# Expert windows with their results added in a pass of their own, a joined router, and one more weight buffer, in a state-space block with mixture of experts followed by two sparse-attention layers

## The chip, the cores and the metric

One core of a Trainium2 chip runs the whole program in one launch. The metric is the device time of that launch in microseconds (us); the median of three runs is compared. The times below that come from the trace count from the start of the profiled span.

## The reference, cut to what matters

512 tokens of width 1024, all in float32. A first block mixes the tokens (convolution and state-space branches), then sends each token to two of 64 experts; two attention layers follow. The part around the change:

```python
# n2 = rmsnorm(h) * (1 + scale) + shift                       512 x 1024
gp = softmax(n2 @ w_grp + b_grp); g_p, g_idx = top_k(gp, 1)     # 8 groups
el = (n2 @ w_er + b_er).reshape(t, 8, 8)                        # 8 experts in each group
ep = softmax(el of the chosen group); e_p, e_loc = top_k(ep, 2)
weights = g_p * e_p / sum(e_p)
for e in 64 experts:                                            # the rows that chose e
    y = (silu(x @ w1[e]) * (x @ w3[e])) @ w2[e]                 # w1, w3: 1024 x 512, w2: 512 x 1024
    out[rows of e] += weights * y
h = h + g2 * out
h = rmsnorm(h, final_g)                                         # then two attention layers
q, k, v, ... = split(rms_norm(h, norm_g) @ w_in)
```

## The kernel before

Activations lie transposed, `xT[:, c, :]` for c = 0 to 7: 128 features by 512 tokens each. The engines' programs are written out by hand, in an order of their own, and meet only in counting semaphores: `pe.wait_ge(S("added"), v)` holds TensorE's queue, and all that is behind it, until `added` has reached v. TensorE is PE in the rows, VectorE DVE, ScalarE ACT, GpSimd POOL, SyncE SP. `TAIL`, `S` and `ring` are large SBUF areas in which many tiles lie, so the rows often name the area and not the tile.

**Router** (`dve_moe`, `pe_moe`, `act_moe`, `dve_router_weights`). The last three of ten output pairs of the mixer (`combine(p)`, p = 7 to 9 and the one after) finish `xT` two features at a time. Between them DVE adds up squares for the norm (`norm_add`), prepares router constants, and computes the rotary angles for the attention layers (`first_angles`, `reduced_angles`). Then come logits, norm, the top choices, counts for each expert (`CNT`), places in a sorted list (`PS[:, 2]`), and a table `TAB` in SBUF: for each expert its first window and its number of windows. A window is 32 rows of one expert. There are 65 windows here: expert 0 has two, the others one each.

**Weights** (`sp_moe`). SP loads w1, w3 and w2 of an expert, 2048 KB each, into one of two sets of three buffers: even experts use the `ring`, odd ones `S`. The first two experts are loaded ahead; each later load waits until the expert two before has used its buffer (`h_mm` for w1 and w3, `y_part` for w2).

**One window on PE** (w of 65; lines are of the profile). It multiplies the gathered rows by w1 and w3 (64 matmul instructions, the first group after the weights' waits, L2228 with `ring` or `S`), gathers the rows of the next window (`gather`, L2228 on `TAIL`, 32 instructions), turns the hidden rows (L525), **adds the rows of window w-1, first half** (`add_rows(0)`, `32*128` matmuls of 512 columns into banks 4 to 7), multiplies by w2 (32 instructions), turns the gathered rows (`gather_turn`, L478), and adds the second half of window w-1 (`add_rows(1)`) into the same four banks. Each of these four matmuls waits until DVE has taken the first half's sum out of its bank (`added`). Two loads of a register from `TAB` and the branches of the loops lead to the next window.

**One window on ACT and DVE.** ACT takes silu (`HS`, L582), copies the gathered rows (`XG`, L584) and copies the result into `YO` (L587), after `rows_mm` has told that the old `YO` is used up. DVE multiplies the halves (`HR`, L720), copies the turned rows (`HT`, L722), adds four of the eight pieces to `xT` (L729), adds the shift to the next rows (`XW`, L699), adds the other four pieces, builds the scatter matrix `G` of this window (L736, L739), and picks the rows of the window after next (L667, L669, L670). After the loop the rows of the last window are added in eight matmuls over all banks (`last_rows`, L747), then squares, root and the first products of the attention layer follow (`pe_second`, `dve_second`).

Of the kernel before, what the change touches and what calls it, by code (L numbers as in the profile page):

```python
# [46 lines left out]
CREDITED = ("h_mm", "ht_ready", "hts_ready", "yo_act", "y_part", "merged")  # L47
ADDED = 17
LAYER_STEPS = 206
ENTRY_ORDER = (0, 2, 4, 6, 1, 3, 5, 7)  # L50
ENTRY_BANK = (7, 0, 1, 2, 3, 4, 5, 6)
# [7 lines left out]
for _kinds in (  # L59
# [3 lines left out]
    (("mod_ready", 1), ("dt_sum", 1), ("ad_ready", 1), ("mod_rest", 1), ("wrg_ready", 1), ("angles_ready", 1), ("rcol_ready", 1), ("gmax_ready", 1), ("ediff_ready", 1), ("cnt_ready", 1), ("windows_ready", 1), ("pos_ready", 1), ("tab_ready", 1), ("spans_ready", 1), ("route_done", 1), ("rows_ready", 1)),  # L63
# [16 lines left out]
R_BIAS, R_LOGITS, R_TOKENS, R_SIGMA, R_COUNT, R_POS, R_TABLE, R_SPANS, R_PLACES, R_ROWS, R_WEIGHTS = range(1, 12)  # L80
# [14 lines left out]
def build(nc, a, out):  # L95

    ctx = ExitStack()
    with ctx:
# [241 lines left out]
        PP, SELP = v3(TAIL[:, 6912:7168], NEXP), XG.rearrange("p (t e g) -> p t e g", t=NT, g=NGRP)  # L340
# [30 lines left out]
        def sp_moe(sp):  # L371
            def load(b, j, e):
                w = [a["w1"], a["w3"], a["w2"]][j][0]
                if j == 2:
                    src = w[bass.ds(e, 1)].rearrange("o (h p i) n -> (o p) h (i n)", p=P, i=2)
                    dst = v3(expert_slot(b, j), 2 * D)
# [20 lines left out]
            with sp.Fori(1, NEXP // 2) as m:  # L397
                for b in range(2):
# [5 lines left out]
                    sp.wait_ge(S("y_part"), CREDIT + end)  # L404
                    load(b, 2, e)
            sp_second(sp)

        def pool_moe(pool):
            pool.wait_ge(S("mix2_ready"), KD)
            pool.wait_ge(S("fp"), 7 * (SSMP + 7))  # L410
            pool.wait_ge(S("vector_milestone"), AFTER["mod_rest"] + 1)
            pool.dma_start(shift_d.rearrange("(c p) -> p c", p=P), MOD[:, 24:32], allow_slow_non_contiguous=True) \
                .then_inc(S("shift_moved"), 16)
            pool.wait_ge(S("shift_moved"), 16)
            pool.dma_start(SHIFT, shift_d.rearrange("(p c) -> p c", c=KD)).then_inc(S("shift_moved"), 16)
            pool_masks(pool)
            pool.iota(IOI, [[1, NWMAX]], base=0, channel_multiplier=0).then_inc(S("iota_ready"), 1)
            for k in range(KD):
                pool.wait_ge(S("h_ready"), k + 1)
                pool.tensor_scalar(nT[:, k, :], xT[:, k, :], MOD[:, 32 + k:33 + k], None, ALU.mult).then_inc(S("n2_ready"), 1)  # L420

            pool_second(pool)

        def pe_moe(pe, mm, stats, n2_turn):
# [27 lines left out]
            nw = NWC[0:NEXP, 0:1].to_broadcast([NEXP, P])  # L452
            for t in range(NT):
                m = place(PS[:, 2, NEXP * t:NEXP * t + NEXP], tot, above[0:NEXP, 0:NEXP], False, t == NT - 1)
            m.then_inc(S("router_product"), 1)
            for n, (l, r_) in enumerate(((tot, above), (nw, ident), (nw, above))):
                m = mm(PS[:, 3, NEXP * n:NEXP * n + NEXP], l, r_[0:NEXP, 0:NEXP], True, True)
# [4 lines left out]
            def spread(columns, bank):  # L462

                for k in range(TOPK):
                    for t in range(NT):
                        m = mm(PS[:, bank + k, P * t:P * t + P], columns[:, k, t:t + 1].to_broadcast([P, P]), ident[:, :], True, True)
                m.then_inc(S("router_product"), 1)
# [8 lines left out]
            def gather_turn():  # L476
                for i in range(2):
                    m = pe.transpose(PS[:, 1, 2 * P + P * i:3 * P + P * i], XG[:, P * i:P * i + P], ident[:, :])  # L478
# [2632 lines left out]
```

## Time and profile before

| | us |
|---|---|
| median of the three runs | 3031.75 |
| lowest, highest | 3026.54, 3033.24 |
| the profiled execution's own time | 3041.79 |
| its span | 3033.4 |
| PE busy, share of the span | 2777.4, 92% |
| DVE busy | 1802.8, 59% |
| ACT, POOL busy | 737.6, 634.6 |
| mean granted clock of TensorE | 0.945 |
| read from memory | 580.34 MB |

The granted clock is a share of full speed: 1 is 2.4 GHz, 0.5 is 1.2 GHz. A share of busy time is a mean over stages with different limits: up to about 906 us the mixer and router run, to about 1850 us the experts, then the two attention layers.

### The profile page before, as it was taken

The numbers are of one execution on the slowest core, as the hardware profiler recorded it, in microseconds if no ns is written. First come the engines' busy times: TensorE is split into PE (matmuls) and PEld (weight loads), VectorE is DVE, ScalarE is ACT, GpSimd is POOL, SyncE is SP. The second block draws the span as 40 slices with busy tenths as digits, with TensorE's granted clock in tenths as the row PEclk, the third lists the DMA queues.
The fourth block names the chain that finished last, engine by engine and source line by source line (L and its number), as shares of the span: only waits on it lengthen the run. The fifth ranks groups of instructions, "written<-read, shape, count | busy, mean of one in ns | idle before, by whom it ended". The sixth has DMA issues, their size and how long they took to land.

```text
span 3033.4 us, 47999 instructions
## 1 busy us (share of the span) xinstructions
PE 2777.4 (92%) x18387; PEld 1738.3 (57%) x18388; DVE 1802.8 (59%) x3165; ACT 737.6 (24%) x1394; POOL 634.6 (21%) x624
## 2 busy tenths in 40 slices
PE   7997999999988888888888878999899999998999
PEld 3444444677864444444444444766568877755687
DVE  3557599528566666666666667843564548246544
ACT  3118002102121111111111112313453113144420
POOL 1006001324420000000000003220165441203642
PEclk9999999999989899888888989999999999999999
DMA  8347221233428999999999995321003222200030
GB/s 230 112 156 260 83 83 56 83 128 122 146 84 351 426 427 427 425 426 427 426 426 427 426 425 207 110 84 56 1 2 111 84 86 99 84 28 1 28 111 28
DMA packets 126421, 584.16 MB, mean 193 GB/s; under 512 B 8756, under 2 KB 27796, under 8 KB 92516
## 3 DMA queue, kind: packets, MB, share of 16 engines
q1 hardware_dynamic: 124064, 581.58, 48.2%
q0 software_dynamic: 480, 0.39, 0.7%
q8 instruction: 74, 1.21, 0.2%
q10 hardware_dynamic: 1764, 0.66, 0.1%
q14 instruction: 39, 0.32, 0.0%
HBM read 580.34 MB, written 2.27 MB: 192 GB/s over the span
## 4 chain that ended last, share of the span: by engine, by line
PE 67%; DMA 22%; DVE 8%; issue 2%; ACT 1%; SPq 0%; POOL 0%; DVEq 0%; ACTq 0%; POOLq 0%
PE PS L2228 33%; PE PS L1973 24%; DMA S<-in_w 20%; PE PS L1041 8%; PE PS L1290 1%; DVE TAIL L1712 1%; DVE RSTD L1668 1%; DMA ring<-in_w_ada 1%; SPq L381 0%; DVE S L1755 0%; DVE tri L2855 0%; DVE xT L729 0%; DMA ring<-decay_rows 0%; DVE PS L1851 0%; DVE S L3030 0%
## 5 line engine op out<-in xcount | busy, mean ns | idle before, releaser
L2228 PE MATMUL PS<-nT,ring 128*128 128x512 f32 x1248 | 546.4, 595 | 4.7 <-DMA ring<-in_w_in 3.3
L729 DVE SCALAR_TENSOR_TENSOR xT<-PS,MOD,xT 128x512 f32<-128x512 f32 x520 | 354.4, 744 | 122.2 <-PE PS L2228 122.2
L2228 PEld LDWEIGHTS PS<-nT,ring 128*128 128x128 f32 x1248 | 235.3, 191 | 288.9 <-issue 282.3
L2228 PE MATMUL PS<-TAIL 128*32 128x256 f32 (+2 forms) x3224 | 341.0, 467 | 19.1 <-DVE TAIL L670 9.9
L2228 PE MATMUL PS<-ring,TAIL 128*32 128x256 f32 (+1 forms) x3296 | 250.1, 453 | 70.9 <-DMA ring<-in_w 62.8
L2228 PE MATMUL PS<-S,TAIL 128*32 128x256 f32 x3072 | 218.9, 440 | 66.0 <-DMA S<-in_w 59.0
L2228 PEld LDWEIGHTS PS<-ring,TAIL 128*32 128x32 f32 (+1 forms) x3296 | 133.3, 128 | 207.3 <-issue 165.4
L2228 PEld LDWEIGHTS PS<-S,TAIL 128*32 128x32 f32 x3072 | 117.2, 123 | 186.8 <-issue 124.2
L2228 PEld LDWEIGHTS PS<-TAIL 128*32 128x32 f32 (+2 forms) x3224 | 152.5, 136 | 109.0 <-issue 24.3
L969 POOL TENSOR_SCALAR nT<-xT,AD 128x512 f32<-128x512 f32 x4 | 6.2, 1563 | 979.1 <-DVE xT L747 979.1
L2031 DVE TENSOR_TENSOR TAIL<-PAIR,PS 128x256 f32<-128x256 f32 x46 | 19.4, 421 | 279.6 <-PE PS L1973 279.5
L2971 DVE SCALAR_TENSOR_TENSOR S<-S,COL 128x512 f32<-128x512 f32 x240 | 170.9, 782 | 0.0
L1973 PE MATMUL PS<-S 128*128 128x256 f32 x712 | 165.1, 379 | 0.0
L1973 PE MATMUL PS<-S,ring 128*128 128x256 f32 x696 | 164.6, 381 | 0.0
L1973 PEld LDWEIGHTS PS<-S 128*128 128x128 f32 x712 | 135.3, 190 | 18.3
L1973 PEld LDWEIGHTS PS<-S,ring 128*128 128x128 f32 x696 | 130.6, 190 | 22.7 <-issue 5.4
L1032 POOL TENSOR_SCALAR TAIL<-TAIL,DT 128x128 f32<-128x128 f32 (+3 forms) x128 | 76.5, 607 | 310.7 <-DVE TAIL L1856 310.2
L2009 POOL TENSOR_TENSOR S<-ring 128x512 f32<-128x512 f32 (+1 forms) x49 | 56.0, 1143 | 400.6 <-PE PS L1973 276.5
L1973 PE MATMUL PS<-nT,ring 128*128 128x256 f32 x528 | 131.1, 393 | 9.1 <-ACT PAIR L2020 8.3
L1973 PE MATMUL PS<-S,TAIL 128*128 128x256 f32 x512 | 118.5, 384 | 4.5 <-DVE S L2988 4.5
L1973 PEld LDWEIGHTS PS<-nT,ring 128*128 128x128 f32 x528 | 103.0, 196 | 29.2 <-ACT PAIR L2020 9.5
L1973 PEld LDWEIGHTS PS<-S,TAIL 128*128 128x128 f32 x512 | 98.9, 193 | 18.7 <-issue 4.9
(485 smaller groups left out, 4240.3 us busy)
## 6 DMA issues: line engine op xcount, KB each, us to landing
ring<-in_w SPq DMA_DIRECT2D x96, 2048.0 KB, 22.3
S<-in_w SPq DMA_DIRECT2D x96, 2048.0 KB, 22.5
ring<-in_w_in SPq DMA_DIRECT2D x40, 2048.0 KB, 7.9
ring<-in_w_ada SPq DMA_DIRECT2D x12, 2048.0 KB, 10.1
TAIL<-decay_rows SPq DMA_DIRECT2D x20, 640.0 KB, 5.4
ring<-in_w_ssm_out SPq DMA_DIRECT2D x4, 2048.0 KB, 7.9
ring<-in_cmp_w SPq DMA_DIRECT2D x4, 2048.0 KB, 8.2
ring<-in_w_out SPq DMA_DIRECT2D x4, 2048.0 KB, 7.7
```

The costliest lines, as they stand in the source:

```text
L729: dve.scalar_tensor_tensor(out=xT[:, c, :], in0=PS[:, 4 + t, :], scalar=MOD[:, 40 + c:41 + c], in1=xT[:, c, :], op0=ALU.mult, op1=ALU.add) ...
L969: pool.tensor_scalar(nT[:, k, :], xT[:, k, :], entry_gain(L, k), None, ALU.mult) \
L1032: pool.tensor_scalar(PB[:, u % 4, b, 0:n], PB[:, u % 4, b, 0:n], RS[:, u % 4, b:b + 1], GT[:, t, g0:g0 + 1], ALU.mult, ALU.mult).then_inc( ...
L1041: return pe.matmul(o, l, r, start=start, stop=stop, skip_group_check=True)
L1290: m = pe.transpose(PS[:, 4 + b, P * j:P * j + P], PB[:, u % 4, b, P * j:P * j + P], ident[:, :])
L1668: ln(dve.reciprocal(RSTD[:, 0:cols_], RSTD[:, 0:cols_]))
L1712: ln(dve.tensor_tensor(tmp[to], src[of], sin[of], ALU.mult))
L1973: m = pe.matmul(to, lhs[:, i, :], rhs[:, i, :], start=start and i == 0, stop=False, skip_group_check=True)
L2009: pool.tensor_tensor(s_[0], a21, a22, ALU.add).then_inc(S("matrix_sum"), 1)
L2031: ln(dve.tensor_tensor(u_, PAIR1, PS[:, zb, 0:THALF], ALU.add))
L2228: return pe.matmul(o, l, r, start=start, stop=stop)
L2971: dve.scalar_tensor_tensor(out=VB[:, c, :], in0=UB[:, c, k:k + T], scalar=w_, in1=VB[:, c, :], op0=ALU.mult, op1=ALU.add) \
```

## The change

What it does, in the order of the program:

- Angles: `first_angles` moves ahead by one output pair, `reduced_angles` too, and its second half becomes `shifted_angles`. POOL makes its index row (`iota`) before a small transfer of the shift instead of after it; the second half of that transfer moves behind four of POOL's eight scalings.
- Router: loops over four token tiles become single wide instructions; the products for the places go from 20 calls to 5; the weights' columns are spread ahead of the first gather; two of the squares of the norm go to PE directly.
- Weights: w2 of expert 2 goes to `nT`, loaded as soon as the table is there; all even experts from 2 on use `nT` for w2.
- Windows: `add_rows` of window w comes after w2's product of the same window w, both halves one behind the other. DVE's loop turns with it. There is no special pass after the loop.
- Entry to the attention layers: queries are computed between the squares, the last squares are added by DVE first; six of eight column sums go from POOL to DVE; the squares and scaling of the final norm move some twenty products later.

```diff
-R_BIAS, R_LOGITS, R_TOKENS, R_SIGMA, R_COUNT, R_POS, R_TABLE, R_SPANS, R_PLACES, R_ROWS, R_WEIGHTS = range(1, 12)
+R_BIAS, R_LOGITS, R_TOKENS, R_SIGMA, R_COUNT, R_POS, R_TABLE, R_SPANS, R_WEIGHTS, R_PLACES, R_ROWS = range(1, 12)
...
             sp.wait_ge(S("vector_milestone"), AFTER["tab_ready"] + 1)
-            with sp.Fori(1, NEXP // 2) as m:
+            sp.wait_ge(S("transposed"), AFTER["n2_turned"] + KD)
+            load(0, 2, 2, True)
+
+            def next_pair(m, first=False):
                 for b in range(2):
...
+                    if b or not first:
+                        sp.wait_ge(S("y_part"), CREDIT + end)
+                        load(b, 2, e, b == 0)
...
-            for t in range(NT):
-                o = PS[:, 2, NEXP * t:NEXP * t + NEXP]
-                place(o, above[:, :], CNT[:, t, :], t == 0)
-                for s_ in range(t):
-                    place(o, ones[:, :], CNT[:, s_, :], False)
+            places = PS[:, 2, 0:NT * NEXP]
+            place(places, above[:, :], CNT.rearrange("p t e -> p (t e)"), True)
+            for t in range(1, NT):
+                place(v3(places, NEXP)[:, t:, :], ones[:, :], CNT[:, 0:NT - t, :], False)
...
-            def add_rows(half, banks, sem=None):
+            def add_rows(half, w):
 
                 for t in range(4):
-                    pe.wait_ge(*banks[t])
+                    pe.wait_ge(S("added"), 8 * w + 4 * half + ADDED - 3 + t)
                     m = mm(PS[:, 4 + t, :], YO[WIN * t:WIN * t + WIN, P * half:P * half + P], G[WIN * t:WIN * t + WIN, :], True, True)
                 m.then_inc(S("rows_mm"), 1)
...
-                        pe.wait_ge(S("yo_act"), CREDIT + w)
-                        pe.wait_ge(S("scatter_ready"), w + 1)
-                        add_rows(0, [(S("added"), 8 * w + ADDED - 3 + t) for t in range(4)])
...
+                pe.wait_ge(S("xg_copied"), w + 2)
+                gather_turn()
+
+                pe.wait_ge(S("hts_ready"), CREDIT + w + 1)
+                expert_landed(pe, b, 2, m_)
+                pe.wait_ge(S("yo_act"), CREDIT + w)
+                for j in range(4):
+                    for t in range(4):
+                        m = mm(PS[WIN * t:WIN * t + WIN, 2, 0:256], HT[:, j, :], w2[:, j, 256 * t:256 * t + 256], j == 0, j == 3)
+                m.then_inc(S("y_part"), 1)
+
+                pe.wait_ge(S("yo_act"), CREDIT + w + 1)
+                pe.wait_ge(S("scatter_ready"), w + 1)
+                add_rows(0, w)
+                add_rows(1, w)
...
                 act.wait_ge(S("y_part"), CREDIT + w + 1)
-                act.wait_ge(S("rows_mm"), 2 * w + 2)
                 act.activation(YO, PS[:, 2, 0:256], ACT.Copy).then_inc(S("yo_act"), 1)
...
-            dve.wait_ge(S("added"), 8 * total + ADDED)
-            for i, c in enumerate(ENTRY_ORDER):
-                dve.wait_ge(S("last_rows"), i + 1)
...
-                if p == 8:
-                    first_angles(dve, link)
-                if p == 9:
-                    reduced_angles(dve, link)
...
+                if p == 7:
+                    dve_router_weights(dve, link, 0)
+                    first_angles(dve, link)
+                if p == 8:
+                    dve_router_weights(dve, link, 3)
+                    reduced_angles(dve, link)
+                if p == 9:
+                    shifted_angles(dve, link)
```

One window on PE, for an odd expert, before. `S` is the area of its weights, `TAIL` holds the rows, `YO` and `G`; the row with `xg_copied,picked` begins the gather, that with `32x256 ... x15` behind `hts_ready` is w2's product, the `128x512` rows are `add_rows`:

```order
L2228 MATMUL PS<-S,TAIL 32x256 [waits row1_landed,row0_landed]
...
L2228 MATMUL PS<-TAIL 32x256 [waits xg_copied,picked]
...
L525 MATMUL PS<-ident,TAIL 128x128 [waits ht_ready]
L484 ISA [waits scatter_ready,yo_act]
L2228 MATMUL PS<-TAIL 128x512 [waits added]
...
L2228 MATMUL PS<-S,TAIL 32x256 [waits row2_landed,hts_ready]
L2228 MATMUL PS<-S,TAIL 32x256 x15
L478 MATMUL PS<-ident,TAIL 128x128 [waits xg_copied]
L478 MATMUL PS<-ident,TAIL 128x128
```

The same place in the changed program:

```order
L2283 MATMUL PS<-S,TAIL 32x256 [waits row1_landed,row0_landed]
...
L2283 MATMUL PS<-TAIL 32x256 [waits xg_copied,picked]
...
L523 MATMUL PS<-ident,TAIL 128x128 [waits ht_ready]
L481 MATMUL PS<-ident,TAIL 128x128 [waits xg_copied]
...
L2283 MATMUL PS<-S,TAIL 32x256 [waits yo_act,row2_landed,hts_ready]
L2283 MATMUL PS<-S,TAIL 32x256 x15
L487 ISA [waits scatter_ready,yo_act]
L2283 MATMUL PS<-TAIL 128x512 [waits added]
L487 REGISTER_ALU
```

The four additions of the first half stood ahead of w2's product and the four of the second half at the end; now all eight stand behind w2's product, and their wait on `yo_act` is for the copy of that very product.

DVE's loop over the windows, before (HR, HT, four additions, XW, four additions, scatter matrix, picks):

```order
L720 TENSOR_TENSOR TAIL<-TAIL,PS 128x128 [waits hs_ready]
L722 COPY TAIL<-PS 128x128 [waits ht_turned]
...
L728 ISA [waits rows_mm]
L729 SCALAR_TENSOR_TENSOR xT<-PS,MOD,xT 128x512 [waits added]
...
L699 TENSOR_TENSOR TAIL<-PS,AD 128x2x4x32 [waits gather_turned]
...
L728 REGISTER_ALU [waits rows_mm]
...
L736 SCALAR_TENSOR_TENSOR TAIL<-TAIL 128x1024
L739 TENSOR_TENSOR TAIL<-TAIL 128x512 [waits scatter_step]
```

And in the changed program, from the loop's branch on:

```order
L746 ISA [waits rows_mm]
L735 SCALAR_TENSOR_TENSOR xT<-PS,MOD,xT 128x512 [waits added]
...
L746 REGISTER_ALU [waits rows_mm]
...
L719 TENSOR_TENSOR TAIL<-TAIL,PS 128x128 [waits hs_ready]
L721 COPY TAIL<-PS 128x128 [waits ht_turned]
...
L699 TENSOR_TENSOR TAIL<-PS,AD 128x2x4x32 [waits gather_turned]
...
L726 SCALAR_TENSOR_TENSOR TAIL<-TAIL 128x1024
L729 TENSOR_TENSOR TAIL<-TAIL 128x512 [waits scatter_step]
```

All eight additions of a window now stand at the head of a turn, ahead of the next window's HR; its scatter matrix stands directly behind its XW.

## Rows read from the trace of the kernel before

**Rows 1.** Busy time by stretch: early windows, then later windows

```profile
core 0: us, PE busy (x) PEld busy (x) DVE busy (x) ACT busy (x) POOL busy (x), PEclk, DMA share, GB/s
932.00:986.90 54.90, 47.46 (x588) 24.30 (x588) 37.33 (x69) 9.21 (x17) 0.00 (x0) 0.94 1.01 422
1112.40:1850.00 737.60, 615.87 (x7350) 313.48 (x7350) 468.05 (x851) 116.54 (x201) 0.00 (x0) 0.88 1.01 426
```

**Rows 2.** Waits in the experts' stretch (total us, times, longest)

```profile
PE PS L2228 <- DMA ring<-in_w: 62.8, 26, 3.8
PE PS L2228 <- DMA S<-in_w: 59.0, 26, 3.8
```

**Rows 3.** Timeline: first matmuls of four windows, first load that waited

```profile
906.44 3.87 PE L2228 MATMUL PS<-ring,TAIL 128*32 128x256 f32 x64 [0.28 <-issue]
...
921.46 7.62 SPq L381 DMA_DIRECT2D ring<-in_w  x3
...
945.77 5.45 PE L2228 MATMUL PS<-ring,TAIL 128*32 128x256 f32 x64 [1.57 <-issue]
...
1820.89 5.24 PE L2228 MATMUL PS<-ring,TAIL 128*32 128x256 f32 x64 [1.91 <-DMA ring<-in_w]
...
1835.65 3.85 PE L2228 MATMUL PS<-S,TAIL 128*32 128x256 f32 x64 [2.40 <-DMA S<-in_w]
```

**Rows 4.** Timeline of one early window, and DVE's additions before it

```profile
954.44 2.73 DVE L729 SCALAR_TENSOR_TENSOR xT<-PS,MOD,xT 128x512 f32<-128x512 f32 x4 [0.91 <-PE PS L2228]
...
959.50 3.85 PE L2228 MATMUL PS<-S,TAIL 128*32 128x256 f32 x64 [1.16 <-issue]
961.11 1.28 DVE L736 SCALAR_TENSOR_TENSOR TAIL<-TAIL 128x1024 f32<-128x1024 f32 x1
962.42 0.69 DVE L739 TENSOR_TENSOR TAIL<-TAIL 128x512 f32<-128x512 f32 x1
...
964.39 1.93 PE L2228 MATMUL PS<-TAIL 128*32 128x256 f32 x32 [1.04 <-DVE TAIL L670]
...
966.39 0.38 ACT L584 ACTIVATE TAIL<-PS 128x256 f32<-128x256 f32 x1 [2.69 <-PE PS L2228]
966.51 1.14 PE L2228 MATMUL PS<-TAIL 32*128 32x512 f32 x8
...
967.58 1.93 PE L2228 MATMUL PS<-S,TAIL 128*32 128x256 f32 x32
967.81 2.73 DVE L729 SCALAR_TENSOR_TENSOR xT<-PS,MOD,xT 128x512 f32<-128x512 f32 x4 [0.91 <-PE PS L2228]
969.44 0.44 PE L478 MATMUL PS<-ident,TAIL 128*128 128x128 f32 x2
969.81 1.90 PE L2228 MATMUL PS<-TAIL 32*128 32x512 f32 x8
970.46 0.41 DVE L699 TENSOR_TENSOR TAIL<-PS,AD 128x256 f32<-128x256 f32 x1
971.75 0.38 ACT L587 ACTIVATE TAIL<-PS 128x256 f32<-128x256 f32 x1 [4.98 <-PE PS L2228]
...
973.28 5.42 PE L2228 MATMUL PS<-ring,TAIL 128*32 128x256 f32 x64 [1.57 <-issue]
```

**Rows 5.** Timeline of the router: waits of DVE, PE and ACT

```profile
850.20 0.65 DVE L610 CAST S<-S 128x128 f32<-128x128 int32 x1 [9.32 <-POOL S L417]
...
858.49 3.34 PE L1973 MATMUL PS<-TAIL,ring 128*128 128x256 f32 x8 [3.88 <-ACT PAIR L2020]
...
876.38 0.69 ACT L2593 ACTIVATE RSTD<-PS,EPSC 128x512 f32<-128x512 f32 x1 [1.95 <-issue]
...
895.18 0.42 DVE L659 TENSOR_TENSOR TAIL<-TAIL,PS 128x256 f32<-128x256 f32 x1 [5.75 <-PE PS L439]
```

**Rows 6.** Timeline after the last window: last additions, squares, first products

```profile
1853.64 5.36 DVE L747 SCALAR_TENSOR_TENSOR xT<-PS,MOD,xT 128x512 f32<-128x512 f32 x8 [1.03 <-PE PS L2228]
...
1855.20 8.07 PE L2228 MATMUL PS<-SQ,ones 128*128 128x512 f32 x16 [0.21 <-ACT SQ L593]
...
1863.11 27.63 PE L2228 MATMUL PS<-nT,ring 128*128 128x512 f32 x64
```

More of the change, by code:

```diff
@@ L403, in sp_moe @@
                     load(b, 1, e)
[L404 to L405 removed]
+                    if b or not first:
+                        sp.wait_ge(S("y_part"), CREDIT + end)
+                        load(b, 2, e, b == 0)
+            next_pair(1, True)
+            with sp.Fori(2, NEXP // 2) as m:
+                next_pair(m)
             sp_second(sp)
@@ new lines, in expert @@
+            def expert(m_, b, spare):
+                e = 2 * m_ + b
+                nwin = table(pe, ROW_NWIN, e, 1, T // WIN)
+                before = table(pe, ROW_BEFORE, e, 0, MAXW)
+                w13 = expert_pair(b)
+                w2 = v3(nT_[:, :] if spare else expert_slot(b, 2), D)
+                with pe.Fori(0, nwin) as i:
+                    window(b, m_, before + i, w13, w2)
+            expert(0, 0, False)
+            expert(0, 1, False)
+            with pe.Fori(1, NEXP // 2) as m_:
+                expert(m_, 0, True)
+                expert(m_, 1, False)
@@ new lines, in dve_moe @@
+            total = table(dve, ROW_END, NEXP - 1, NEXP, MAXW)
+            halves(0)
+            dve.wait_ge(S("added"), ADDED)
+            scatter(0, RID[:, 0:1], SPANS[:, 0, 2:3])
+            with dve.Fori(0, total - 1) as v:
+                for half in range(2):
+                    dve.wait_ge(S("rows_mm"), CREDIT + 2 * v + 1 + half)
+                    for t in range(4):
+                        dve.wait_ge(S("added"), 8 * v + 4 * half + t + ADDED - 7)
+                        add(2 * t + half, t, "added")
+                halves(v + 1)
+                scatter(v + 1, RID[:, bass.ds(v + 1, 1)], SPANS[:, 0, bass.ds(v + 3, 1)])
@@ new lines, in dve_moe @@
+            dve.wait_ge(S("rows_mm"), 2 * total + CREDIT - 1)
+            for t in range(4):
+                dve.wait_ge(S("added"), 8 * total + t + ADDED - 15)
+                add(2 * t, t, "added")
+                dve.wait_ge(S("added"), 8 * total + t + ADDED - 7)
+                dve.memset(SPARE[:, 2:3], 0.0).then_inc(S("h2_ready"), 1)
+            dve.wait_ge(S("rows_mm"), 2 * total + CREDIT)
+            for t in range(4):
+                add(2 * t + 1, t, "h2_ready")
+            squares = both_square(4)
@@ L749, in dve_moe @@
+            dve.wait_ge(S("square_ready"), SQ_BOTH + 6)
+            dve.tensor_tensor(squares, squares, both_square(5), ALU.add).then_inc(S("square_folded"), 1)
+            for i in (6, 7):
+                dve.wait_ge(S("square_ready"), SQ_BOTH + i + 1)
+                dve.wait_ge(S("square_folded"), i - 5)
+                dve.tensor_tensor(squares, squares, both_square(i), ALU.add).then_inc(S("square_folded"), 1)
             rstd()
@@ L1504, in act_second @@
                     evac(SBV[:, t, :])
+                    if L == 0 and t < 2:
+                        act.wait_ge(S("kcd_ready"), L + 1)
+                        for k in range(4 * t, 4 * t + 4):
+                            norm_square(act, SQ_FIN, k, xT[:, k, :])
                 proj_first(5)
@@ L1773, in dve_second @@
                         ln(i_)
+                if L == 0:
+                    for i in range(1, KD):
+                        norm_add(dve, SQ_FIN, i)
                 for q in range(5, PRJ):
                     proj_combine(q)
+                    if L == 0 and q == 5:
+                        final_norm()
                 def softplus(h):
```

312 lines of the change are left out of this document (149 added, 163 removed).

## Prediction

> **What bounds the kernel now.** I read the busy time by stretch first. In the experts' stretch the DMA engines are busy all the time, share 1.01 at 426 GB/s [rows 1]. An expert's three matrices are 3 x 2048 KB = 6.29 MB, which at 426 GB/s is 14.77 us. The distance of two windows late in the loop is just that, 1835.65 - 1820.89 = 14.76, and PE's last wait before each of them is for the weights [rows 3]. The list of waits has 26 + 26 such waits, 121.8 us in all [rows 2]. So from about the fifteenth window on the loads are the bound.
>
> That is not so in the early windows. There the distance is 959.50 - 945.77 = 13.73 and 973.28 - 959.50 = 13.78, and what ended the idle time before them is "issue", not a landing [rows 3, 4]. Those 13.75 us are what PE, ACT and DVE need for one window when no weight is late. The margin below the loads is 14.76 - 13.75 = 1.0 us. This is the number on which the case turns: whatever adds more than 1.0 us to the chain of one window makes the chain the bound, and it is paid some 60 times.
>
> The chain of an early window is read from the timeline [rows 4]. First products at 959.50, gather at 964.39 (it waited 1.04 for DVE's picks), first half of the rows of the window before at 966.51, then two things side by side: w2's product on PE, 967.58 to 969.51, and DVE's four additions, 967.81 to 970.54. The second half's matmuls (969.81, stretched to 1.90 us) wait for those additions one by one, since both halves use the same four banks. From the end of the additions to the next window's first product it is 973.28 - 970.54 = 2.74, and for the window before 959.50 - (954.44 + 2.73) = 2.33: the last matmul, the loops' branches and two register loads. Mean 2.5.
>
> **The change, part by part.**
>
> *The windows.* `add_rows` now takes the result of the same window. What was side by side becomes a row: gather, turn, w2's product, copy to `YO`, first half, four additions, second half, next window. From the start g of the gather, by durations and gaps of [rows 4]:
> - g + 2.4: the gathered rows are copied (964.39 to 966.39 + 0.38), g + 2.5 the turn starts, g + 2.85 w2's product (the turn holds PE 969.81 - 969.44 = 0.37).
> - g + 4.8 the product ends (1.93), g + 5.2 `YO` is copied (0.38 and two hand-overs).
> - The scatter matrix is ready a little later: turn's end g + 2.9, XW 0.41, L736 1.28, L739 0.69 with gaps of 0.03 to 0.1, g + 5.45. With the wait passed, first matmul of the first half at g + 5.55.
> - Additions begin 967.81 - 966.51 = 1.30 later, and I add 0.2 for register steps that now stand between these matmuls: g + 7.05. They take 2.73: g + 9.78.
> - The next window starts 2.5 later: g + 12.3.
>
> The gather no longer waits for picks, as they are made a turn earlier; it starts right behind the first products, 3.65 after their start when these take 3.85. So one window takes 3.65 + 12.3 = 15.95 us at the least. That is above 14.76, and the loads stop being the bound.
>
> *The clock.* The first products take 3.85 at 959.50 and 5.45 at 945.77 [rows 3, 4]. The mean granted clock is 0.94 in the early and 0.88 in the later stretch [rows 1]; in these 1.6 us more the same 64 instructions run partly at 1.2 GHz instead of 2.4. PE's idle time before them was 1.16 and 1.57. In the new order PE has from the end of w2's product to the next window 12.3 - 4.8 = 7.5 us with only eight short matmuls in it. The price per window lies between nothing and the 1.6 of a row, or more if the low level begins late in the gap. Most windows should pay; I take 1.25, which makes a window 17.2 us.
>
> The Trainium skill, "TensorE: Matmul & The Clock Gate", section "Loop structure matters more than you think", says that a loop that waits before its matmuls runs them at the low clock. By that rule every window pays the row's 1.6, a window takes 17.55 and the time is 22 us above my sum. Its "Perfetto Trace Analysis", section "Matmuls", asks that groups rotate through banks so that one's evacuation overlaps the next one's products; the trace shows that overlap in the old order only (additions 967.81 to 970.54 beside w2's product), and this change gives it up.
>
> From first to last window before: 1835.65 - 906.44 = 929.2. New: one step inside expert 0 without register loads but with a late silu on ACT, 15.5, and 63 x 17.2 = 1083.6, together 1099.1. Term: **+170**. Bounds: all windows at the high clock 14.5 + 63 x 15.95 = 1019, +90; 18.5 a window +252.
>
> *One more weight buffer.* It brings one load of 186 (14.76 / 3 = 4.9 us) forward into idle time. With the loads no longer the bound it is worth 0; if they still are, 4.9.
>
> *The router.* DVE idled 9.32 us for POOL's index row, after which its angles made PE wait 3.88 and run 3.34 instead of about 1.9 [rows 5]: 5.3 gained, since the row now comes before the transfer and the angles are spread. Its angle work also delayed the last pair, 1.7, and the two squares sent to PE save about 2 before the root at 876.38. Wide instructions save 1.4 in the choices; of DVE's 5.75 wait for the places [rows 5], 20 calls against 5 save about 5 with the joined position steps; spreading the weights behind other work 2.6. Term: **-18**, bounds -10 and -22. All of it is on the path to the first window, whichever way the loop is bound.
>
> *The entry to the attention layers.* Before, the last additions began 18.0 after the last window's start (1853.64 - 1835.65) and the queries 27.5 after it (1863.11, behind 8.07 of squares). The two query groups are half of 27.63, 13.8 [rows 6], so they ended at 41.3. Now additions begin at 3.65 + 1.25 + 7.05 = 12.0 and the first query at about 14.7, after POOL's scaling; 13.8 and five square products (8.07 / 8 = 1.0 each at most) end it at about 33. That is -8; the norm sum taken out of the way gives -2. Term: **-10**, bounds -5 and -12. Column sums on DVE and the later final norm lie beside PE's projections, which are PE's own bound there; 0, up to +5 without that cover.
>
> **Sum**: +170 - 18 - 10 = +142. Against the profiled execution's own time (3041.79, which is 0.33% above the median) that is 3184; against the median 3031.75 + 142 = **3174**.
>
> **The rivals.**
>
> *The loads stay the bound, and it is faster.* For it: DMA share 1.01 and 52 waits for landings [rows 1, 2]. "Identifying the Most-Contended Engine" in the skill's "Perfetto Trace Analysis" says to look at the engine with the highest use, which is the DMA; by it a new order on the others costs nothing. Mechanism and price: the loads that now start at 921.46 [rows 3] start after two windows, at 906.44 - 18 + 15.5 + 3.85 = 907.8, 13.6 earlier, less 4.9 for the load brought forward, less 10 at the entry: 3031.75 - 28.5 = 3003. It decides if a window's chain is under 14.76. That needs 1.2 us off my chain even at the full clock; each link is a row, and additions, product and copy must follow each other. Chance 0.08.
>
> *Slower, but the clock stays high*: 15.95 a window, +90 - 28 = +62, 3094. Against it: 7.5 nearly empty us for PE, where 1.2 to 1.6 of idle time go with the low level now. With its neighbours below 16.3 a window, chance 0.08.
>
> *Slower, and the clock costs more*: 18.5 a window, +252 - 28 = +224, 3256. If the low level covers all first products and what follows. Above 18.2 a window, chance 0.07.
>
> **How the numbers follow.** My case, 16.3 to 18.2 a window, 3116 to 3237 (63 x 16.3 + 15.5 - 929.2 - 28 = +85; 63 x 18.2 likewise +205), has 0.76. The range takes it and half of its slow-side and fast-side neighbours: 3100 to 3240. A measurement here tells about 0.2%, 6 us, from no change. Slower 0.91, faster 0.08, same 0.01.
>
> **What would show it.** Right: the DMA share in the experts' stretch falls to about 14.76 / 17.2 = 0.86 and no first product waits for a landing; windows stand 17.2 apart; w2's product, the copy, eight additions lie one behind the other on PE, ACT and DVE; the first window starts near 888. Wrong: share still 1.01 and windows 14.76 apart (then 3003), or the time from the additions to the next window is shorter than 2.5 us.

## The result, and the profile after

The changed kernel takes 3234.43 us (median of four runs, 3229.66 to 3236.95), the kernel before 3029.14 beside it: ratio 1.066, 95% interval 1.064 to 1.068. By the ratio it is slower by 200 us; the two medians differ by 205. The predicted 3174 is 60 us short of it, and the time lies inside the range of 3100 to 3240 by only 6 us. The profiled execution has a span of 3234.5 us, against 3033.4 before: 201.1 more.

Where this lies is read first by stretch, as in [rows 1]. This is the later part of the experts' stretch in the changed kernel:

```profile
core 0: us, PE busy (x) PEld busy (x) DVE busy (x) ACT busy (x) POOL busy (x), PEclk, DMA share, GB/s
1110.00:1850.00 740.00, 643.12 (x6070) 313.32 (x6071) 390.29 (x701) 95.40 (x164) 0.00 (x0) 0.78 0.87 352
```

The DMA share has fallen from 1.01 to 0.87, so the loads are no longer the bound. The granted clock has fallen from 0.88 to 0.78. In the list of waits of the same kernel (total us, times, longest) PE's waits for landings [rows 2] are gone, and these have come:

```profile
PE PS L2283 <- DVE xT L735: 60.6, 64, 0.9
PE PS L2283 <- DVE TAIL L729: 48.1, 63, 0.8
```

L735 are the additions to `xT` (L729 in [rows 4]), L729 is now the end of the scatter matrix. One window in the timeline of the changed kernel, from its first products to those of the next (start us, us, engine, line, ...):

```profile
1111.39 5.26 PE L2283 MATMUL PS<-S,TAIL 128*32 128x256 f32 x64 [0.20 <-issue]
...
1116.45 1.92 PE L2283 MATMUL PS<-TAIL 128*32 128x256 f32 x32
...
1118.31 0.33 PE L523 MATMUL PS<-ident,TAIL 128*128 128x128 f32 x1
...
1119.23 1.93 PE L2283 MATMUL PS<-S,TAIL 128*32 128x256 f32 x32
...
1119.68 1.28 DVE L726 SCALAR_TENSOR_TENSOR TAIL<-TAIL 128x1024 f32<-128x1024 f32 x1
1120.99 0.69 DVE L729 TENSOR_TENSOR TAIL<-TAIL 128x512 f32<-128x512 f32 x1
1121.23 0.38 ACT L592 ACTIVATE TAIL<-PS 128x256 f32<-128x256 f32 x1 [2.42 <-PE PS L2283]
...
1121.93 1.46 PE L2283 MATMUL PS<-TAIL 32*128 32x512 f32 x8 [0.77 <-DVE TAIL L729]
...
1123.53 2.73 DVE L735 SCALAR_TENSOR_TENSOR xT<-PS,MOD,xT 128x512 f32<-128x512 f32 x4 [0.63 <-PE PS L2283]
...
1124.33 4.04 PE L2283 MATMUL PS<-TAIL 32*128 32x512 f32 x8 [0.95 <-DVE xT L735]
...
1128.99 1.51 PE L2283 MATMUL PS<-ring,TAIL 128*32 128x256 f32 x12 [0.62 <-issue]
```

What was side by side in [rows 4] is a row now: w2's product, copy to `YO` and scatter matrix, first half, additions, second half. Each half is four matmuls, two records each. Those of the second half are drawn out over 4.04 us, one matmul after each addition, where the first half takes 1.46. The low level of the clock shows already there: single records of the first half take 0.69 and 0.59 us, those of the second half, from its second matmul on, 1.22 and 1.06. The first products take 5.26 here.

The ends of the experts' stretch, and the way out of it, in PE's timeline of the changed kernel (the two ends of the loop, then the last window's rows, the first square and query, the first projection):

```profile
900.49 3.85 PE L2283 MATMUL PS<-ring,TAIL 128*32 128x256 f32 x64
...
2043.26 5.25 PE L2283 MATMUL PS<-S,TAIL 128*32 128x256 f32 x64 [0.21 <-issue]
...
2053.78 1.45 PE L2283 MATMUL PS<-TAIL 32*128 32x512 f32 x8 [0.77 <-DVE TAIL L729]
2056.18 4.72 PE L2283 MATMUL PS<-TAIL 32*128 32x512 f32 x8 [0.95 <-DVE xT L735]
2060.83 2.08 PE L1074 MATMUL PS<-SQ,ones 128*128 128x512 f32 x2
2062.70 3.62 PE L2283 MATMUL PS<-nT,ring 128*128 128x512 f32 x4
...
2095.82 1.89 PE L2028 MATMUL PS<-nT,ring 128*128 128x256 f32 x8
```

The 201.1 us fall apart like this, against [rows 3]:
- to the first window 900.49 against 906.44: -5.95
- first to last window 1142.8 against 929.2: +213.6. The first step is 15.8; then 63 steps of 17.9 on average (17.3, 17.6, 18.5 and 18.3 by turns)
- last window to the end 1191.2 against 1197.75: -6.5, of which 4.3 up to the first projection

### The profile page after: what moved, and what is told of

Same layout as the page of the kernel before. It is cut to its first block, busy times and chain, and to the rows that moved or that the text cites. A ratio compares the mean times of both kernels' runs of the same rounds, so it can differ in the third digit from the quotient of the medians.

```text
span 3234.5 us, 47850 instructions
## 1 busy us (share of the span) xinstructions
PE 2980.9 (92%) x18351; PEld 1817.2 (56%) x18352; DVE 1813.5 (56%) x3163; ACT 737.2 (23%) x1394; POOL 619.2 (19%) x612
## 3 DMA queue, kind: packets, MB, share of 16 engines
q8 instruction: 76, 1.25, 0.2%
## 4 chain that ended last, share of the span: by engine, by line
PE 81%; DVE 12%; issue 3%; ACT 2%; DMA 2%; DVEq 0%; SPq 0%; ACTq 0%
PE PS L2283 49%; PE PS L2028 22%; PE PS L1054 7%; DVE TAIL L726 3%; DVE xT L735 2%; DVE TAIL L729 1%; PE PS L1331 1%; PE PS L481 1%; DVE TAIL L1762 1%; ACT TAIL L590 1%; DVE RSTD L1715 1%; DMA ring<-decay_rows 1%; DMA ring<-in_w_ada 0%; DVE S L1805 0%; DVE tri L2916 0%
## 5 line engine op out<-in xcount | busy, mean ns | idle before, releaser
L2283 PE MATMUL PS<-TAIL 128*32 128x256 f32 (+2 forms) x3208 | 497.6, 522 | 115.4 <-DVE xT L735 61.6
L735 DVE SCALAR_TENSOR_TENSOR xT<-PS,MOD,xT 128x512 f32<-128x512 f32 x520 | 354.7, 744 | 187.6 <-PE PS L2283 187.6
L2283 PEld LDWEIGHTS PS<-TAIL 128*32 128x32 f32 (+2 forms) x3208 | 231.4, 147 | 300.2 <-DVE xT L735 170.0
L2283 PEld LDWEIGHTS PS<-nT,ring 128*128 128x128 f32 x1248 | 236.4, 192 | 289.6 <-issue 282.6
L2283 PE MATMUL PS<-S,TAIL 128*32 128x256 f32 x3072 | 239.6, 472 | 6.3 <-issue 6.3
L2283 PE MATMUL PS<-ring,TAIL 128*32 128x256 f32 (+1 forms) x2304 | 211.6, 527 | 18.8 <-issue 18.7
L2283 PEld LDWEIGHTS PS<-ring,TAIL 128*32 128x32 f32 (+1 forms) x2304 | 107.8, 148 | 156.5 <-issue 138.3
L588 ACT ACTIVATE TAIL<-PS 128x128 f32<-128x128 f32 x65 | 18.0, 277 | 745.9 <-PE PS L2283 745.9
L2086 DVE TENSOR_TENSOR TAIL<-PAIR,PS 128x256 f32<-128x256 f32 x46 | 19.4, 421 | 265.0 <-PE PS L2028 264.9
L719 DVE TENSOR_TENSOR TAIL<-TAIL,PS 128x128 f32<-128x128 f32 x65 | 18.7, 288 | 236.3 <-ACT TAIL L588 236.3
## 6 DMA issues: line engine op xcount, KB each, us to landing
S<-in_w SPq DMA_DIRECT2D x96, 2048.0 KB, 12.3
ring<-in_w_ada SPq DMA_DIRECT2D x12, 2048.0 KB, 10.6
```

What stands on the lines that cost most here:

```text
L735: dve.scalar_tensor_tensor(out=xT[:, c, :], in0=PS[:, 4 + t, :], scalar=MOD[:, 40 + c:41 + c], in1=xT[:, c, :], op0=ALU.mult, op1=ALU.add) ...
L2283: return pe.matmul(o, l, r, start=start, stop=stop)
```

## The experiments

Nine kernels ran. They start from the changed kernel or, where the text says so, from one of the others, so that one thing at a time goes back or comes in. Times are medians, ratios those to the kernel before on the same chip.

**The old order of the windows alone (e1_old)**

```diff
-                pe.wait_ge(S("xg_copied"), w + 2)
-                gather_turn()
+                pe.wait_ge(S("yo_act"), CREDIT + w)
+                pe.wait_ge(S("scatter_ready"), w + 1)
+                add_rows(0, w)
...
+                pe.wait_ge(S("xg_copied"), w + 2)
+                gather_turn()
+                add_rows(1, w)
-                pe.wait_ge(S("yo_act"), CREDIT + w + 1)
-                pe.wait_ge(S("scatter_ready"), w + 1)
-                add_rows(0, w)
-                add_rows(1, w)
```

(`w` of `add_rows` counts a window of zeros ahead of the first; DVE's loop, the two memsets and ACT's wait are as before too.)

> The changed kernel with the old order of the windows alone: rows of window w-1 are added beside the products of window w again, and DVE's loop with them; router, angles, spare weight buffer and the new entry to the attention layers stay. Theory (the windows' chain is the whole loss): the loop is bound by the loads again, windows 14.76 us apart, DMA share about 1.0 in the experts' stretch, and the rest of the change shows its own worth: about 10 at the head, 5 from the buffer, 0 to 3 at the entry, so 3012 (3003 to 3022) where the kernel before takes 3029. Rival (something else of the change, the wide instructions or the column sums on DVE, costs as well): 3030 or above.

Measured: 3024.03 (12 runs, 3013.63 to 3031.81), ratio 0.9965, interval 0.9949 to 0.9982. So the order of the windows is the whole loss, (1.0662 - 0.9965) x 3033.55 = 211 us, and the rest of the change gives 11. The loop is bound by the loads again; last window and first projection in the timeline of this kernel:

```profile
1827.71 5.39 PE L2293 MATMUL PS<-S,TAIL 128*32 128x256 f32 x64 [1.85 <-DMA S<-in_w]
...
1845.34 2.40 PE L2293 MATMUL PS<-TAIL 32*128 32x512 f32 x8 [5.11 <-DVE TAIL L735]
1848.68 4.72 PE L2293 MATMUL PS<-TAIL 32*128 32x512 f32 x8 [0.94 <-DVE xT L741]
1853.33 2.08 PE L1084 MATMUL PS<-SQ,ones 128*128 128x512 f32 x2
...
1887.88 1.89 PE L2038 MATMUL PS<-nT,ring 128*128 128x256 f32 x8
```

It is 12 us above what I expected, and lies between the theory's 3003 to 3022 and the rival's 3030. The head does its part, the first window starts 9.5 us sooner than before. The entry costs where I expected a gain: from last window to first projection it takes 60.2 us, 3.4 more than before (1892.47 - 1835.65 = 56.8). The last rows in the kernel before, all over eight banks:

```profile
1851.50 3.49 PE L2228 MATMUL PS<-TAIL 32*128 32x512 f32 x16 [4.87 <-DVE TAIL L739]
```

They begin 1.8 later after the last window's start in e1_old, behind first products of 5.39 instead of 3.85 [rows 3]. Through four banks in two halves they hold PE for 8.0 us (1845.34 to 1853.33), where it was 3.7 (1851.50 to 1855.20 [rows 6]). The squares and queries behind them take 2.7 less. The spare buffer gave nothing either, which the next kernel shows. The rest of the 12 us isn't placed: the profiled execution took 3014.37, ten less than the median.

**No spare buffer (e2_nospare)**: all even experts use the ring for w2.

```diff
-            load(0, 2, 2, True)
...
-            next_pair(1, True)
+            next_pair(1)
...
-                expert(m_, 0, True)
+                expert(m_, 0, False)
```

> As the kernel with the old order of the windows (e1_old), but w2 of every even expert goes to the ring again, so that there is no spare buffer. Theory (the loop is bound by the loads, one load of 4.9 us less comes ahead of it): 5 us slower than e1_old, about 3017. Rival (the buffer is worth nothing even then, since the idle time of the DMA lies elsewhere): equal to e1_old within 2 us.

Measured: 3030.42 (12 runs, 3014.20 to 3039.44), ratio 0.9981, interval 0.9964 to 0.9997. It overlaps with that of e1_old, so the times alone don't tell 5 us from none. The profiles do: first to last window 1827.71 - 896.94 = 930.8 us with the buffer, 1828.52 - 897.52 = 931.0 without. Why is in the DMA engines' share from 885 to 960 us, in tenths, 1.875 us for each digit; first e1_old, then e2_nospare:

```profile
DMA  0005996000000008999970389999999899999999
```

```profile
DMA  0000000000000006799999989999999999999999
```

The spare load runs at 891 to 898, into idle time. But the loads that follow at 913 are then done at about 924, and the DMA stands nearly idle to about 927, when expert 1's first products (923.1 to 926.9) set the next buffers free. Without the buffer the third load fills just that hole. A load moved out of a hole leaves a hole.

**Other banks for the second half (e3_banks)**

```diff
+ROW_BANK = ((4, 5, 6, 7), (1, 2, 3, 4))
...
                 for t in range(4):
-                    pe.wait_ge(S("added"), 8 * w + 4 * half + ADDED - 3 + t)
-                    m = mm(PS[:, 4 + t, :],
+                    if not half or t == 3:
+                        pe.wait_ge(S("added"), 8 * w + ADDED + half)
+                    m = mm(PS[:, ROW_BANK[half][t], :],
...
+                pe.wait_ge(S("added"), 8 * w + ADDED - 1)
                 gather()
```

> The changed kernel and its order, but the second half of the rows goes to PSUM banks 1, 2, 3 and 4 instead of 4 to 7, so that three of its four matmuls don't wait for DVE's additions of the first half (one wait of the next gather for bank 3 comes in). Theory (what the new order costs is above all the wait of 2.7 us for the shared banks, and the clock that falls in it): the chain falls to about 13.8 us, the loads are the bound again, windows 14.8 apart, 3000 to 3015. Rival (the order itself costs, by the copy and the scatter matrix that stand behind w2's product): windows at 16 or more, 3110 to 3180.

Measured: 3008.53 (3005.22 to 3012.76), ratio 0.991, interval 0.989 to 0.993. The new order without the shared banks is 226 us faster than with them, as the theory had it, and 0.9% faster than the kernel before. In the profiles first to last window is 931.0 us, against 1142.8 with the shared banks and 929.2 before. So the windows are no faster than before; the gain over the kernel before is 9.0 at the head, 6.7 at the entry and 9.8 behind the first projection, and the last no run ties to an edit. One window and the next in its timeline, then PE's waits for landings, then the stretch (granted clock 0.95, share 1.01):

```profile
1111.96 1.93 PE L2288 MATMUL PS<-nT,TAIL 128*32 128x256 f32 x32
...
1114.68 3.23 PE L2288 MATMUL PS<-TAIL 32*128 32x512 f32 x16 [0.79 <-DVE TAIL L733]
...
1115.99 5.36 DVE L739 SCALAR_TENSOR_TENSOR xT<-PS,MOD,xT 128x512 f32<-128x512 f32 x8 [0.36 <-PE PS L2288]
...
1119.47 3.89 PE L2288 MATMUL PS<-S,TAIL 128*32 128x256 f32 x64 [1.55 <-DMA S<-in_w]
```

```profile
PE PS L2288 <- DMA ring<-in_w: 45.3, 23, 2.4
PE PS L2288 <- DMA S<-in_w: 37.4, 24, 2.4
```

```profile
1110.00:1820.00 710.00, 572.76 (x7075) 300.78 (x7068) 449.17 (x817) 111.66 (x192) 0.00 (x0) 0.95 1.01 426
```

Both halves are one piece of 3.23 us, DVE's eight additions run on into the next first products, and the loads are the bound. The edit also leaves one of the second half's four waits; a single wait with the shared banks kept is e9_onewait below, which gives 51 of the 226 us. The early windows stand 13.5 and 13.9 us apart where the clock is high, which is this chain without the loads.

**Fillers, 128 rows (e4_fill)**

```diff
+            def idle(n):
+                for i in range(n):
+                    mm(PS[:, 0, 2 * P:3 * P], ident[:, :], ones[:, :], True, True)
...
+                idle(3)
...
                 add_rows(0, w)
+                idle(3)
                 add_rows(1, w)
+                idle(2)
```

(and one ahead of each of three matmuls in `add_rows(1)`; they compute nothing that is used)

> The changed kernel with 11 matmuls of 128x128 for each window that compute nothing that is used (into a free part of bank 0), put where PE waits: 3 before the first half of the rows, 3 between the halves, 1 before each of three matmuls of the second half, 2 behind it. Theory (the 5.2 to 6.6 us of the first products, against 3.85, are the clock that fell while PE waited): first products back near 3.9, windows 16.4 us apart, 3140 (3110 to 3170). Rival (the products are slow for another reason, such as transfers into the same memory): first products as before, and the fillers cost their own time, 3234 to 3290.

Measured: 3430.91 (3425.30 to 3441.72), ratio 1.131, interval 1.128 to 1.134. Neither theory nor rival: windows stand 21.1 us apart. The second half of one window, rows and fillers by turns:

```profile
1119.10 1.12 PE L2292 MATMUL PS<-TAIL 32*128 32x512 f32 x2
1120.15 0.30 PEld L2292 LDWEIGHTS PS<-ones,ident 128*128 128x128 f32 x2 [0.76 <-issue]
1120.15 0.49 PE L2292 MATMUL PS<-ones,ident 128*128 128x128 f32 x2
...
1123.42 0.50 PEld L2292 LDWEIGHTS PS<-ones,ident 128*128 128x128 f32 x2 [1.08 <-issue]
```

In front of each group of fillers that stands behind rows, PE's weight load is idle for 0.76 us and more that nothing in the profile explains. A row matmul with its filler takes 1.5 us, where one row matmul follows the other after 0.66 in the changed kernel, at DVE's pace. The fillers made the wait that they were to fill. So this is no clean test of the clock. What it shows is that PE is busy for 698.8 of 710 us from 1110 to 1820, the granted clock there is 0.83, and the first products take 4.6 to 6.2.

**Fillers of the rows' own form (e5_fill32)**: the same with `ident[0:WIN, :]` and `ones[0:WIN, :]`, and 2 in place of 3.

> The changed kernel with fillers again, since those of e4_fill (128 rows by 128) cost 0.76 us of idle time each beside their own time in its timeline, where PE goes from matmuls of 32 rows to matmuls of 128 and back. Now the 9 fillers for each window (2 before the first half of the rows, 2 between the halves, 1 before each of three matmuls of the second half, 2 behind it) have the form of the matmuls beside them, 32 rows by 128 columns. They compute nothing that is used. Theory (the clock makes the first products slow, and full gaps keep it up): first products near 3.9, windows 16.0 to 16.6 us apart, 3115 to 3155. Rival (short matmuls don't bring the clock back, or something else makes the first products slow): 3225 to 3290.

Measured: 3212.32 (3207.49 to 3229.46), ratio 1.060, interval 1.056 to 1.064. It is 22 us faster than the changed kernel, a fifth of what the theory asks, and outside both ranges. The stretch has a granted clock of 0.80 (0.79 in the same stretch of the changed kernel):

```profile
1110.00:1820.00 710.00, 644.40 (x6679) 385.13 (x6671) 378.62 (x682) 93.83 (x162) 0.00 (x0) 0.80 0.88 356
```

The gaps around the rows are filled in part: PE is busy for 644 of 710 us, against 618 in the changed kernel, and still waits 0.84 us for DVE ahead of a second half. The fillers cost no time of their own, as the windows' distance less what the first products take above 3.85 is 16.0 us in both kernels. The clock stays nearly where it was.

**0.7 us more for DVE in each window (e6_longer_after, e7_longer_banks)**

```diff
             def scatter(w, column, nxt):
+                dve.tensor_reduce(TAIL[:, 10656:10657], POSB[:, 0:T], AX_X, ALU.add).then_inc(S("scatter_step"), 1)
...
-                dve.wait_ge(S("scatter_step"), w + 1)
+                dve.wait_ge(S("scatter_step"), 2 * w + 2)
```

> The changed kernel with 0.7 us more work for DVE in each window, in front of the scatter matrix: a sum over 512 columns that is used nowhere. Theory (the chain through the scatter matrix sets the distance of the windows): 0.7 us and a little more for each of 65 windows, 3275 to 3300. Rival (DVE's matrix isn't on the chain, the copy of the result is): 3234 to 3250.

> The same 0.7 us for each window in the kernel with other banks for the second half (e3_banks, 3008.5). Theory (its chain is about 13.6 us, and the loads at 14.76 are the bound): nothing, 3005 to 3015. Rival (the chain is the bound there too, or the loads are no bound of their own): 45 us more, 3050.

Measured for the changed kernel with it: 3288.45 (3286.71 to 3289.25), ratio 1.084, interval 1.082 to 1.085: 54.0 us more, 0.83 for each of 65 windows. Windows stand 18.5 and 19.0 apart, 18.73 on average against 17.89. The added instruction puts the scatter matrix off by 0.6 us, and the first products take 6.0 on average instead of 5.74; the two make up the 0.84. All is paid, so the chain through the scatter matrix sets the distance.

With other banks it is 3038.43 (10 runs, 3021.74 to 3048.39), ratio 1.001, interval 0.999 to 1.003: 30 us more than e3_banks, not the nothing that I expected, nor the 54. In the profiles 18.4 of it lie between first and last window (949.4 against 931.0), 2.8 ahead and 8.3 behind, where the edit has no work. PE's waits in its experts' stretch:

```profile
PE PS L2289 <- DVE TAIL L734: 86.3, 64, 1.4
PE PS L2289 <- issue: 84.9, 63, 1.6
```

Not one wait for a landing is left, and windows stand 14.86 apart (63 steps). Where the clock is high they stand 14.1 and 14.5 apart, under 14.76, but in 23 of 65 windows the first products take 5.4 instead of 3.85 and the sum goes over it. In e3_banks there are 22 such windows, but its shorter chain makes up for them before the loads notice. The margin under the loads was 1.0 us at the full clock, less in fact. The DMA share from 1110 to 1820 us is 1.01 in this kernel as well, so the share alone doesn't tell that the loads are the bound.

**One part of the router undone (e8_squares)**, on e3_banks:

```diff
-                if k == KD - 3:
-                    pe.wait_ge(S("square_used"), SQ_N2 + KD - 3)
-                    pe.matmul(PS[:, 4, :], ones[:, :], square_sum(SQ_N2), start=True, stop=False, skip_group_check=True) \
-                        .then_inc(S("square_used"), 1)
-                if k >= KD - 2:
-                    pe.wait_ge(S("square_ready"), SQ_N2 + k + 1)
-                    pe.matmul(PS[:, 4, :], ones[:, :], SQ[:, k % 2, :], start=False, stop=k == KD - 1, skip_group_check=True) \
-                        .then_inc(S("square_used"), 1)
+                if k == KD - 1:
+                    norm_sum(pe, SQ_N2, 4)
...
-                    if 2 <= n < KD - 1:
+                    if n >= 2:
                         norm_add(dve, SQ_N2, n - 1)
+            norm_add(dve, SQ_N2, KD - 1)
```

> The kernel with other banks (e3_banks) with one part of the router undone: DVE adds the last two squares of the norm again and PE makes one product of the sum, where the changed kernel gives PE three products. Theory (in the changed kernel the first of these products waits 1.12 us for DVE and holds the transposes behind it, and the three stand in front of the root; from the last addition to xT to the root it is 8.3 us there against 5.2 before): root and first window 2 to 3 us earlier, time 2 to 3 us less. Rival (my prediction's step: the two squares on PE save 2 us): 2 us later.

Measured: 3009.09 (2998.95 to 3025.19), ratio 0.993, interval 0.991 to 0.995, which the time can't tell from e3_banks. The profile can. PE after the last addition to `xT` (867.90 on DVE in the changed kernel), first the changed kernel, then this one (its mixer runs 4.0 us earlier):

```profile
867.03 1.88 PE L2283 MATMUL PS<-xT,S 128*72 128x512 f32 x4
870.02 1.13 PE L2595 MATMUL PS<-TAIL,ones 128*128 128x512 f32 x2 [1.12 <-DVE TAIL L805]
870.98 1.47 PE L2613 MATMUL PS<-ident,nT 128*128 128x128 f32 x12
...
875.10 1.02 PE L2599 MATMUL PS<-SQ,ones 128*128 128x512 f32 x2
```

```profile
864.73 1.47 PE L2612 MATMUL PS<-ident,nT 128*128 128x128 f32 x12
866.04 1.88 PE L2288 MATMUL PS<-xT,S 128*72 128x512 f32 x4
868.54 1.12 PE L813 MATMUL PS<-TAIL,ones 128*128 128x512 f32 x2 [0.62 <-DVE TAIL L809]
```

With DVE adding, the transposes aren't held behind a product that waits, and the last sum comes 2.5 us sooner. The reciprocal behind the root comes 2.2 us earlier, as the theory had it, but the first gathered rows only 1.3. The step of mine that the squares on PE save 2 us has the wrong sign.

**One wait for the second half (e9_onewait)**, on the changed kernel:

```diff
-                    pe.wait_ge(S("added"), 8 * w + 4 * half + ADDED - 3 + t)
+                    pe.wait_ge(S("added"), 8 * w + 4 * half + ADDED - 3 + max(t, 3 * half))
```

> The changed kernel, but the second half of the rows waits once, for the fourth addition, and then runs its four matmuls one behind the other, instead of one matmul after each addition. PE is then idle for about 3.3 us in one piece, and three matmuls more stand behind the last addition, 3 x 0.36 = 1.1 us. Theory (idle time of PE alone makes the clock fall): first products at 6.0 to 6.6 us in most windows, windows 19 us and more, 3300 or above. Rival (not the idle time but the matmuls drawn out over 4 us go with the low clock; the kernel with other banks is idle for 1.2 to 2.4 us before its first products and has a granted clock of 0.96): first products near 4.5 or less, windows 17.5 us or less, 3210 or below.

Measured: 3183.10 (3179.26 to 3186.83), ratio 1.050, interval 1.048 to 1.051. One wait, later than three of the four, makes the kernel 51 us faster. PE in its timeline:

```profile
1126.74 1.45 PE L2283 MATMUL PS<-TAIL 32*128 32x512 f32 x8 [0.79 <-DVE TAIL L729]
1131.12 2.09 PE L2283 MATMUL PS<-TAIL 32*128 32x512 f32 x8 [2.92 <-DVE xT L735]
1133.41 4.93 PE L2283 MATMUL PS<-S,TAIL 128*32 128x256 f32 x64 [0.21 <-issue]
```

Windows stand 17.1 apart and the first products take 4.9 on average (5.75 in the changed kernel). The theory that idle time of PE alone makes the price is refuted: it is idle for 2.9 us in one piece, and pays less. The rival has the right direction and a size between the two: its time is inside the rival's bound of 3210, but the first products came down to 4.9, not 4.5.

## Why the prediction was right, and where its sizes were off

**The bound.** Right. That whatever adds more than 1.0 us to the chain of one window makes the chain the bound is what happened, and e6 and e7 show both sides: first to last window, the same instruction is paid in full in one kernel (53.6 us) and by a third in the other (18.4).

**The windows' chain at the full clock, 15.95.** Right. From the gather's start the first half begins at 1121.93 - 1116.45 = 5.48 (predicted 5.55), the additions at 7.08 (7.05), the next window at 12.54 (12.3). The 63 steps of 17.89, less what the first products take above 3.85 (mean 5.75), make 16.0; e9_onewait gives 17.08 - (4.92 - 3.85) = 16.0 too, e5_fill32 17.62 - (5.46 - 3.85) as well. The first step inside expert 0 is 15.8 (15.5).

**The clock, 1.25 a window.** This is the term that was mis-sized: the first products cost 1.9 above the full clock and the step is 17.9 instead of 17.2. Over 63 steps this is 43 us, and with the first step all of the 44 by which the windows' term was short (+213.6 against +170). I took a value between nothing and the 1.6 of one row and wrote that it could be more if the low level begins late in the gap; it was 2.7 us (6.6 against 3.85) in every fourth window. The row was a poor guide, and the trace of the kernel before could have said so: first products take 6.1 to 6.6 us in eight of its 65 windows, hidden there under the loads. The rule of the Trainium skill that I weighed, "TensorE: Matmul & The Clock Gate", section "Loop structure matters more than you think", would have given 3196, nearer to the 3234. That section speaks of a long wait for a DMA ahead of the matmuls. The longest here is 3.8 us, in the kernel before [rows 2], at 0.88. Put as the prediction put it, for any wait, it isn't borne out: e3_banks waits 1.1 to 2.4 us ahead of first products in the same loop and has a granted clock of 0.95, the changed kernel waits 0.2 to 0.7 there at 0.78, and e9_onewait waits 2.9 us in one piece where the changed kernel waits four times, and pays less.

What the low level follows is open. e3_banks (rows in one piece, 0.95), e9_onewait (one gap of 2.9 us, 0.80), the changed kernel (rows drawn out over 4.0 us, 0.78) and e5_fill32 (gaps filled in part, 0.80) fit no rule that I can name. Nor is it the amount of work in a window: e1_old and e3_banks do the same every 14.8 us, at 0.88 and 0.95.

That the time came to lie inside the range is in part luck. Windows, router and entry all fell short on the same side, by 43.6, 12 and 3.5 us, and together left 6 us of the range.

**The cause named.** I put the loss down to the order, which makes one row of w2's product, copy, additions and second half. e3_banks corrects this: the order costs nothing when the second half has other banks (first to last window 931.0, and 930.8 in the old order of e1_old). The four shared banks in this order do it. Of the 3.1 us that a window takes beyond the loads' 14.76, 1.2 are the chain at the full clock and 1.9 the first products at the low level; both go with the shared banks, and why the second does is the open point above. The sharing is what the prediction had seen in [rows 4] ("since both halves use the same four banks") and hadn't followed. The rule that I cited from the Trainium skill, "Perfetto Trace Analysis", section "Matmuls", that groups rotate through banks, was the one that mattered: kept in the new order it is worth 226 us over the kernel.

**The router, -18.** Mis-sized by half. In every profile of a kernel with this router, the gathered rows of the first window come 9.3 to 9.9 us sooner, counted from one of DVE's instructions of the mixer at 820 us that all share (10.6 in e8_squares). The changed kernel's own profile shows only 5.95, since its mixer ran 4.0 us later before any changed code; in e1_old, where it didn't, the first window starts 9.5 sooner. By parts: the last additions to `xT` come 7.2 sooner (predicted 5.3 + 1.7). Then the squares give back 3.1 of it, where I had 2 more. The choices give 1.3 (1.4). Places and position steps give 3.0 (about 5), and the last 2.6, from spreading the weights, is 0.9: the gather now stands behind that spread on PE, which is busy without a gap from 886.34 to 900.49.

**The entry, -10.** Mis-sized: from the last window to the first projection it is 52.6 us against 56.8, -4.3. The additions began 12.1 after the last window's start (predicted 12.0), but the first query at 19.4, not 14.7. The step that failed is that the query waits only for POOL's scaling; it doesn't: on PE's queue it stands behind the second half's matmuls, which wait for all four additions, and a first square, 2056.18 to 2062.70. In e3_banks, where they don't wait, the way is 50.1.

Behind that point the profiles differ by more than any edit: from the first projection to the end it is 1140.9 before, 1138.6 in the changed kernel, 1124.7 in e1_old, 1131.1 in e3_banks and 1123.8 in e8_squares. What column sums on DVE and the later norm are worth can't be told in this.

**The spare buffer, 0.** Right for the changed kernel. The second half of the sentence, 4.9 if the loads are the bound, is wrong: in e1_old they are, and it is 0.2. The number came from the length of a load, without asking what the DMA does between that load and the next buffer that comes free. The same slip is in the rival of 3003.

**The sum.** -5.95 + 213.6 - 6.5 = 201.1 in the profile, against +142: +43.6 from the windows, +12 from the router (4.0 of it the mixer's own), +3.5 from the entry (short by 5.7 up to the first projection, 2.3 gained behind it).

## What to carry to other kernels

When work is moved so that a result is used in the same pass, look at where it lands and not only at when: two halves in the same four PSUM banks cost 226 us here, 212 of them between first and last window; with three of the second half's four matmuls in banks that were free by then they cost nothing. A loop that is held by its loads has a margin which is worth knowing to a tenth of a microsecond, and it shrinks when PE's clock dips. An extra buffer is worth the length of its load only if the DMA isn't idle again before the next buffer comes free.

## What the runs showed of the hardware

- Matmuls of 128 rows put between matmuls of 32 rows cost far more than themselves: PE's weight load is idle for 0.76 us and more where it goes from rows to fillers, and 11 in each window make the kernel 197 us slower (e4_fill), where 9 fillers of 32 rows cost nothing (e5_fill32).
- Waiting once is better than waiting four times: four matmuls after one wait of 2.9 us take 2.09 us, one after each addition 4.04, and the next 64 products 4.9 instead of 5.75 (51 us over the kernel).
- A higher busy share of PE did not go with a higher granted clock. From 1110 to 1820 us it is 0.83 with PE busy 98% of the time (e4_fill), 0.80 with 91% (e5_fill32), 0.95 with 81% (e3_banks). The share itself grows at the low level, where the first products count as busy for 5.4 us instead of 3.85.
